# Encoder layer: mixer weights cast in DRAM during the own-tile stage, three key/value buffers, one buffer for a slot's result

**Profiler page.** How to read it: one execution, slowest core, us unless ns; L and a number is a source line. 1 busy time by engine, 2 the same in 40 slices (tenths; PEclk the granted TensorE clock), 3 DMA queues, 4 the chain that set the end, 5 groups by cost and what they waited for, 6 DMA issues and landing times. The chain is left out here.

```text
span 2941.4 us, 64940 instructions; the slowest of 8 cores (2922.7 to 2941.4 us)
## 1 busy us (share of the span) xinstructions
PE 2343.5 (80%) x23997; PEld 1378.6 (47%) x24304; DVE 1778.9 (60%) x2150; ACT 1697.4 (58%) x2357; POOL 820.5 (28%) x1326
## 2 busy tenths in 40 slices
PE   2699994888855678888888877878775569999999
PEld 1455552667751233333334444434443346666666
DVE  0166665234444899999999999879896322222221
ACT  3467763234346788889898878878775322222211
POOL 0167765234464221210102111021132112222222
PEclk9799996898987899999999999999998689999999
DMA  6667633011011222222223334354458621111110
GB/s 217 185 188 202 195 116 102 30 45 37 18 36 36 71 67 95 93 93 102 102 98 117 118 124 140 134 145 131 153 165 183 156 59 42 37 37 37 37 37 23
DMA packets 93957, 294.31 MB, mean 100 GB/s; under 512 B 11344, under 2 KB 23632, under 8 KB 91472
## 3 DMA queue, kind: packets, MB, share of 16 engines
q1 hardware_dynamic: 82576, 262.87, 25.9%
q0 software_dynamic: 11072, 27.27, 5.7%
HBM read 283.67 MB, written 33.69 MB: 108 GB/s over the span
## 5 line engine op out<-in xcount | busy, mean ns | idle before, releaser
L1406 DVE TENSOR_SCALAR_CACHE_REDUCE junk<-score,thr 128x512 uint8<-128x512 f32 (+15 forms) x194 | 912.5, 4703 | 28.9 <-POOL thr L1329 4.6
L1301 ACT ACTIVATE E<-pp 128x1024 bf16<-128x1024 f32 x544 | 557.7, 1027 | 265.2 <-PE pp L1218 252.0
L1299 ACT ACTIVATE E<-pp 128x1024 bf16<-128x1024 f32 x544 | 545.1, 1031 | 19.1 <-PE pp L1202 18.9
L1211 PE MATMUL pp<-qT,KT 64*128 64x128 bf16 x2176 | 218.6, 222 | 173.9 <-DMA KT<-KT_scr 80.8
L1236 PE MATMUL pp<-E,dgw 128*128 128x512 bf16 x1008 | 325.1, 399 | 16.0 <-issue 9.9
L1211 PEld LDWEIGHTS pp<-qT,KT 64*128 64x128 bf16 x2176 | 131.7, 96 | 325.3 <-issue 318.0
L1248 PEld LDWEIGHTS pp<-V,E 128*128 128x128 bf16 x4352 | 197.7, 100 | 157.5 <-issue 81.8
L1558 PE MATMUL pp<-x1T,score 128*128 128x128 bf16 x4096 | 238.6, 221 | 34.5 <-ACT rr L1597 34.5
L1337 POOL TENSOR_SCALAR sst<-sst 128x2 f32<-128x2 f32 x15 | 10.7, 711 | 897.2 <-ACT sjunk L1279 897.2
L1201 PE MATMUL pp<-IKT,iqT 64*128 64x512 bf16 x544 | 213.3, 392 | 53.5 <-ACT E L1299 26.3
L1558 PEld LDWEIGHTS pp<-x1T,score 128*128 128x128 bf16 x4096 | 235.1, 99 | 40.4 <-issue 36.7
(11 more groups left out here) (232 smaller groups left out, 4067.1 us busy)
## 6 DMA issues: line engine op xcount, KB each, us to landing
V<-V_scr SPq DMA_DIRECT2D x136, 520.0 KB, 4.8
KT<-KT_scr SPq DMA_DIRECT2D x136, 512.0 KB, 3.7
xt<-xb SPq DMA_DIRECT2D x64, 512.0 KB, 5.5
stw<-w_in SPq DMA_DIRECT2D x8, 1572.0 KB, 8.1
V_scr<-Vg SPq DMA_DIRECT2D x16, 520.0 KB, 3.0
wa<-w_ada SPq DMA_DIRECT2D x2, 4096.0 KB, 28.1
wab<-w_ada POOLq DMA_DIRECT2D x4, 2048.0 KB, 23.5
KT_scr<-KTg SPq DMA_DIRECT2D x16, 512.0 KB, 3.1
```

The costliest lines, as they stand in the source:

```text
L1211: pe.matmul(bank[:, j * 128:(j + 1) * 128], lhsT=kt_t[0:64, j, kt * 128:(kt + 1) * 128], rhs=q_t[0:64, j, :], start=(j == 0), stop=False, ...
L1299: act.activation(out=E[t % NE][:], in_=TP[t % 2][:], func=AF.Relu).then_inc(a_ev, 1)
L1301: act.activation(out=E[t % NE][:], in_=TP[t % 2][:], func=AF.Exp, scale=0.125).then_inc(a_ev, 1)
L1406: dve.tensor_scalar(out=junk8[:, 0:nk], in0=sc[:, 0:nk], scalar1=t[:, k:k + 1], scalar2=0.0, op0=OP.is_ge, op1=OP.add, accum_out=ct[:, k:k ...
```

**Starting point.**

- three timed runs: 2941.86, 3050.08, 3053.23 us (median 3050.08)
- profiled execution: 2942.94 us
- its span on the slowest core: 2941.4 us (all cores: 2922.7 to 2941.4)
- busy, TensorE / VectorE / ScalarE / GpSimd: 2343.5 / 1778.9 / 1697.4 / 820.5 us
- mean granted TensorE clock: 0.926
- read from / written to DRAM: 283.67 / 33.69 MB

**Reference program.**

```python
# D=1024, B=2, S=8192, 8 heads of 64, top_k=256, chunk 64, D_FF=4096
h = rms_norm(x, g_norm1) * (1.0 + sc1) + sh1
q, k, v, iq, ik, iw, ca, cg = split(h @ w_in)          # q, k normalised per head; rotary on q, k, iq, ik
# block of 128 queries:
rel   = relu(einsum('bthd,bsd->bths', iq_b, ik) * 64 ** -0.5)
score = where(admissible, einsum('bths,bth->bts', rel, iw_b), -inf)
_, idx = top_k(score, 256)
attn  = softmax(q_b . k[idx] * 64 ** -0.5) . v[idx]    # 8 heads
conv  = silu(layer_norm(depthwise_conv31(ca * sigmoid(cg))))
mixed = concat(rms_norm(attn), rms_norm(conv))
x = x + gt1 * (mixed @ w_out)
h2 = rms_norm(x, g_norm2) * (1.0 + sc2) + sh2
x = x + gt2 * (square(relu(h2 @ w_ff1)) @ w_ff2)
```

**Patch.** Three scratch tensors in DRAM hold the weights as bf16. In each of the first 20 steps of the own-tile stage GpSimd issues one DMA from DRAM to DRAM that casts a block of up to 2 MB of float32. The loads of the attention stage take the bf16 copy. Keys and values get three buffers. To make room, `ab` and `mixa` go from two buffers to one each, and the square's unused output goes to `sjunk`, now 512 wide, in place of `ajunk`. The store semaphores of `mixa` stay two.

```diff
+    wo_scr = scr("wo_scr", [D, D])
+    w1_scr = scr("w1_scr", [D, 4 * D])
+    w2_scr = scr("w2_scr", [4 * D, D])
...
+        casts = [(w_out, wo_scr, k, 2) for k in range(0, 8, 2)] + [(w_ff1, w1_scr, k, 1) for k in range(8)] + [(w_ff2, w2_scr, k, 4) for k in range(0, 32, 4)]
+
         def own_pool():
...
             for s in range(NOT + K_END):
+
+                for src, dst, k, m in casts[s:s + 1]:
+                    pool.dma_start(out=dst[k * 128:(k + m) * 128, :], in_=src[k * 128:(k + m) * 128, :]).then_inc(w_cast, 16)
...
-        sjunk = sb(p3, "sjunk", [128, 480], BF16)
+        sjunk = sb(p3, "sjunk", [128, 512], BF16)
...
-        KT3 = ring(p3, "KT3_", 2, [128, 4, 512], BF16)
-        V3 = ring(p3, "V3_", 2, [128, 4, 520], BF16)
+        NKV = 3
+        KT3 = ring(p3, "KT3_", NKV, [128, 4, 512], BF16)
+        V3 = ring(p3, "V3_", NKV, [128, 4, 520], BF16)
...
-        ajunk = sb(p3, "ajunk", [128, 512], BF16)
...
-        ab = ring(p3, "ab", 2, [128, 512], BF16)
-        mixa = ring(p3, "mixa", 2, [128, 4, 128], BF16)
+        ab = sb(p3, "ab", [128, 512], BF16)
+        mixa = sb(p3, "mixa", [128, 4, 128], BF16)
...
         def wait_place(what):
             kind, n = what
+            w_pool.wait_ge(w_cast, 16 * len(casts))
...
-                    pool.dma_start(out=Wok[k], in_=w_out[k * 128:(k + 1) * 128, :]).then_inc(w_ldo, 16)
+                    pool.dma_start(out=Wok[k], in_=wo_scr[k * 128:(k + 1) * 128, :]).then_inc(w_ldo, 16)
...
-                    pool.dma_start(out=W1k[k], in_=w_ff1[k * 128:(k + 1) * 128, :]).then_inc(w_ld1, 16)
+                    pool.dma_start(out=W1k[k], in_=w1_scr[k * 128:(k + 1) * 128, :]).then_inc(w_ld1, 16)
...
-                    pool.dma_start(out=W2f[f], in_=w_ff2[f * 128:(f + 1) * 128, :]).then_inc(w_ld2, 16)
+                    pool.dma_start(out=W2f[f], in_=w2_scr[f * 128:(f + 1) * 128, :]).then_inc(w_ld2, 16)
...
         def kv_load(k):
             n_, g_ = glist[k]
-            if k >= 2:
-                pn, pg = glist[k - 2]
+            if k >= NKV:
+                pn, pg = glist[k - NKV]
                 w_sp.wait_ge(a_con, con_of(("a", pn, 4 * pg + 3)))
-            sp.dma_start(out=KT3[k % 2][:], in_=KT_scr[g_]).then_inc(a_K[k % 2], 16)
-            sp.dma_start(out=V3[k % 2][:], in_=V_scr[g_]).then_inc(a_V[k % 2], 16)
+            sp.dma_start(out=KT3[k % NKV][:], in_=KT_scr[g_]).then_inc(a_K[k % NKV], 16)
+            sp.dma_start(out=V3[k % NKV][:], in_=V_scr[g_]).then_inc(a_V[k % NKV], 16)
...
-                    w_act.wait_ge(a_mst[n % 2], 16 * (n // 2))
-                    act.activation(out=mixa[n % 2][:], in_=PPh[2 * (t % 2)][:, 0:512].rearrange("p (k t) -> p k t", k=4), func=AF.Copy).then_inc(a_ev, 1)
+                    if n >= 1:
+                        w_act.wait_ge(a_mst[(n - 1) % 2], 16 * ((n - 1) // 2 + 1))
+                    act.activation(out=mixa[:], in_=PPh[2 * (t % 2)][:, 0:512].rearrange("p (k t) -> p k t", k=4), func=AF.Copy).then_inc(a_ev, 1)
...
-            if n >= 2:
-                w_pool.wait_ge(a_fill, fill_of(("x", n - 2, 0)))
-            pool.tensor_scalar(out=ab[n % 2][:], in0=attn[n % 2][:], scalar1=t[:, 1:2], scalar2=None, op0=OP.mult).then_inc(a_rs, 1)
+            if n >= 1:
+                w_pool.wait_ge(a_fill, fill_of(("x", n - 1, 0)))
+            pool.tensor_scalar(out=ab[:], in0=attn[n % 2][:], scalar1=t[:, 1:2], scalar2=None, op0=OP.mult).then_inc(a_rs, 1)
```

More of the change, by code:

```diff
@@ L602, in build_nc @@
         mixc = ring(own, "mixc", 2, [128, 4, 128], BF16)
+        w_cast = sem("mixer_weights_cast")
         o_const = sem("own_const_loaded")
@@ L1022, in build_nc @@
         a_q = [sem("qT_loaded%d" % i) for i in range(2)]
-        a_K = [sem("K_loaded%d" % i) for i in range(2)]
-        a_V = [sem("V_loaded%d" % i) for i in range(2)]
+        a_K = [sem("K_loaded%d" % i) for i in range(NKV)]
+        a_V = [sem("V_loaded%d" % i) for i in range(NKV)]
         a_dgw = sem("head_weights_made")
@@ L1175, in att_sp @@
                     w_sp.wait_ge(a_ev, fill_of(("x", n, 0)))
-                    sp.dma_start(out=mix_scr[n][:, 0:4, :], in_=mixa[n % 2][:]).then_inc(a_mst[n % 2], 16)
+                    sp.dma_start(out=mix_scr[n][:, 0:4, :], in_=mixa[:]).then_inc(a_mst[n % 2], 16)
                 n = s - 2
@@ L1205, in pe_fill @@
                 k = gbase[n] + g
-                kt_t, q_t, m_t = KT3[k % 2], qT3[n % 2], Mall[n % 2]
+                kt_t, q_t, m_t = KT3[k % NKV], qT3[n % 2], Mall[n % 2]
                 c0 = g * 512 + kt * 128
                 w_pe.wait_ge(a_q[n % 2], 16 * (n // 2 + 1))
-                w_pe.wait_ge(a_K[k % 2], 16 * (k // 2 + 1))
+                w_pe.wait_ge(a_K[k % NKV], 16 * (k // NKV + 1))
                 for j in range(4):
@@ L1221, in pe_fill @@
                 for pr in range(4):
-                    last = pe.transpose(PPh[2 * (t % 2)][:, pr * 128:(pr + 1) * 128], ab[n % 2][:, pr * 128:(pr + 1) * 128], ident_b[:])
+                    last = pe.transpose(PPh[2 * (t % 2)][:, pr * 128:(pr + 1) * 128], ab[:, pr * 128:(pr + 1) * 128], ident_b[:])
                 last.then_inc(a_fill, 1)
@@ L1240, in pe_consume @@
                 k = gbase[n] + g
-                w_pe.wait_ge(a_V[k % 2], 16 * (k // 2 + 1))
+                w_pe.wait_ge(a_V[k % NKV], 16 * (k // NKV + 1))
                 w_pe.wait_ge(a_fin, 4 * n)
@@ L1248, in pe_consume @@
                         last = pe.matmul(PB[po][:, hc:hc + 65], lhsT=E[t % NE][:, par * 512 + j * 128:par * 512 + (j + 1) * 128],
-                                         rhs=V3[k % 2][:, kt, h * 65:(h + 1) * 65],
+                                         rhs=V3[k % NKV][:, kt, h * 65:(h + 1) * 65],
                                          start=(i == 0 and h % 4 == 0), stop=(i == 4 * ngs[n] - 1 and h % 4 == 3), skip_group_check=True)
@@ L1283, in act_squares @@
             w_act.wait_ge(a_asq, n)
-            act.activation(out=ajunk[:], in_=attn[n % 2][:], func=AF.Square, accum_out=ast[n % 2][:, 0:1]).then_inc(a_asq, 1)
+            act.activation(out=sjunk[:], in_=attn[n % 2][:], func=AF.Square, accum_out=ast[n % 2][:, 0:1]).then_inc(a_asq, 1)
         def att_act():
```

**Outcome.** About level: a run takes 0.41% less time than it did.

The changed kernel takes 2938.24 us in the median of 17 executions, the kernel before 2942.49 us in the median of 17. The ratio of the compared executions is 0.9959, with a 95% interval of 0.9943 to 0.9975. That is 12 us less, between 7 and 17; 2917 us was forecast.

The account below looks back on a forecast made before the run. VectorE's threshold searches bound the middle of the attention stage, later TensorE's chain with stops for key tiles. Sum: 2942 - 30 (attention stage) + 5 (own-tile stage) + 0 (result buffers) = 2917 us, range 2880 to 3035.

Parts of the forecast that it names:

- -30 from the attention stage: Attention stage: TensorE's stops for key tiles shorten by about half, 35 us; some 5 lie under VectorE's time, leaving 30 off.
- +5 from the own-tile stage: Own-tile stage: the added casts fit beside its work, but slower x loads in the first steps may cost 5 us.
- slower x loads during the first steps may cost 5 us.: Own-tile stage: 18.9 MB of casts, about 112 us of all engines, fit beside 419 us; only early x loads slow, 5 us.
- The way to the other side: Own-tile stage: casts crowd x loads, GpSimd's issue holds norm steps; +90 us, 3003 us; slower by over 2% given 0.08.
- a third buffer doesn't move that request: Attention stage, slot changes: first keys are requested behind the query load, so a third key/value buffer leaves that request where it is.
- Mostly at slot changes: Attention stage from 1750 us: TensorE's 13 stops for key tiles, 70.6 us, were placed mostly where one slot follows another.
- The bf16 loads: Attention stage: weights loaded as bf16 read half the bytes, so key stops shorten by about half, 35 us; 30 us off.
- The estimate of half the engine time: Weight loads between 2100 and 2350 us: as bf16, about half of the casting queue's 73 us for 12.31 MB.
- Why the first keys of a slot come late: SyncE, slot changes: the query load precedes the key loads and waits for the last score product of the slot two before.
- VectorE's bound: Middle of the attention stage: VectorE's threshold searches set the pace, busy 191.7 of 200 us; some 5 us of stops hidden.
- The result buffers: Single result buffers give their place back well before the next slot, so going from two to one costs 0.

**Why the prediction was wrong.**

The main cause of the measured outcome: the change takes 54.2 us off the attention stage and puts 30.6 us on the own-tile stage. The first comes from the further key/value buffer and from weight loads of half the DMA time, which leave TensorE 26.6 us of stops in place of 68.1; the second from seven casts issued within 24 us at the start of the stage, beside which x loads took up to 43.0 us. The second is not inherent: with the same casts issued eight steps later, the own-tile stage took 398.6 us in place of 431.9 (401.3 before), and the kernel 0.9818 of the time before, in place of 0.9959.

- **The forecast** was 2917 us, 25 less than before, as -30 from the attention stage and +5 from the own-tile stage. Measured were 12 us less (interval 7 to 17). The range of 2880 to 3035 us held the time; the move was 12 us in place of 25. Both terms were too small, and in the profiled execution, 23 us shorter in the mean of the cores, their errors of 24 and 26 us cancelled: that its sum is so near the forecast is luck.

- **The step that cost the forecast: "slower x loads during the first steps may cost 5 us."** They cost 30.6. The prediction spread 112 us of DMA work over a stage of 419 us and said that it fits. The amount was about right: 103 us with the casts issued eight steps later, 123 us in the changed kernel (31.1% of 395 us). Its place was not looked at. One cast for each step is no pace in a pipeline's nearly empty first steps: seven casts were issued within 24 us, the DMA engines were busy 0.94 of the first 60 us, x loads took up to 43.0 us in place of 8.4, and TensorE did 5.03 us of work in place of 21.29. The way to the other side that the prediction named was in part this one (x loads crowded by the casts, and GpSimd's steps held by their issue, +90 us), so the crowding was seen and its size was put wrong both times; the issue has no part in it that shows, as the same 20 casts issued later left the stage at 398.6 us.

- **The step that failed in the attention stage: "a third buffer doesn't move that request", and so brings nothing.** It is true of the request at a slot's first group, and the later groups were left out. With two buffers the load of a group can only be issued once the group two before it is consumed, so one group is ahead. Before, TensorE stood 37.2 us at later groups and 30.9 at first ones (means of the cores). "Mostly at slot changes" held by place and not by cause: 32 of the 37.2 us were at the last group of a slot, close to the change, but the query load that the prediction blamed doesn't stand ahead of that group's keys. With three key/value buffers and the single result buffers, and neither casts nor bf16 loads, the attention stage took 37.4 us less, ratio 0.9874, and the stops at later groups were gone; on top of the bf16 loads the same buffers gave 26.2 (1447.0 to 1420.8).

- **The bf16 loads: 30 us forecast, 28.0 measured** with the casts and bf16 loads and two buffers. The estimate of half the engine time held: 73 us for 12.31 MB became 40 us for 13.11 MB. The step from there did not: the stops were to shorten by half, 35 us, and shortened by 17 on the slowest core (70.6 to 53.3) and by 22 in the mean (68.1 to 46.3), hardly at all at first groups (30.9 to 29.6). In the mean, 4 us more came from waits for value tiles and 4.5 from TensorE's own work, which took 465.2 us in place of 469.7 at a granted clock of 0.91 in place of 0.90, both later than 850 us into the stage. So the closeness of 28.0 to 30 is in part luck. Nor do the two parts add up: 37.4 and 28.0 apart, 54.2 together, 11 less than the sum, since both shorten the same stops.

- **Why the first keys of a slot come late** was right: the query load, which waits for the last score product of the slot two before, stands ahead of them. With the changed kernel's first two key and value loads of a slot put ahead of it, the stops at first groups went from 26.1 us to 0 and the attention stage from 1420.8 to 1399.8.

- **VectorE's bound** was right: up to slot 9's mask both kernels agree to 0.1 us. The whole gain comes after it. In place of 35 us of stops saved, 5 of them hidden, 42 us were saved (68.1 to 26.6, mean of the cores) and 54 came off the stage. The surplus can be read from the traces, in the mean of the cores and later than 850 us into the stage: TensorE's own work took 457.4 us in place of 469.7 and its waits for value tiles 0.3 in place of 4.4, while its waits for masks and for `ab` grew by 5. The granted clock of this stretch was 0.94 in place of 0.90; TensorE stopped less in it.

- **The result buffers: 0 forecast.** No run has them alone, so what they cost or give is not shown by itself. In the changed kernel ScalarE's writes of `mixa` waited, from 1750 us on, for TensorE alone (13.0 us, against 11.8 before) and never for a store; TensorE's wait for `ab` is 15.8 us, against 14.2.

- **Left open:** the profiled execution is 21.6 us shorter than the one before, and the compared executions 12; those of the changed kernel lie between 2921 and 2940 us, those with the casts eight steps later between 2887 and 2893. In which stage the longer ones lose their time was not seen.

The Trainium skill, "DMA: Bandwidth & Descriptors", section "Queues, rings and completion order", says that a DMA engine goes round between the queues that have work and takes a whole packet from each. The turns themselves are not recorded here; what the records show goes with it. In the changed kernel a cast moved 32 KB at a time, in 3.1 us at the median over the own-tile stage and 4.4 us between 465 and 525 us, where a row of 4 KB of an x load took 0.16 us. During the x load of 27.6 us, 96 of the large records (on average six for each engine, 4.6 us each, 27.5 us in sum) and 148 of the rows were served; during that of 43.0 us, 128 (eight for each engine, 4.4 us each, 35 us in sum) and 507. So the load waits behind a few large transfers on each engine. That their size is what counts, and not the bytes outstanding, was not isolated. The same page, "Issuing engines are not separate DMA queues", states that DMAs of SyncE and GpSimd run on the same 16 engines; the x loads of SyncE, at 43.0 us beside GpSimd's casts and 8.4 at most without them, agree.

**What to carry to other kernels.**

Background DMA that fits a stage by its sum still needs a pace: in a software pipeline, tie it to work that really takes time, and keep it away from the filling steps, where the engines' first inputs are loaded and the issuing engine runs ahead. Sort the stops for a load by their position in the loop before you say what a further buffer is worth: stops inside a slot ask for depth, stops at its first group for another order of the requests. A slot's last group belongs to the first kind here, although it stands close to the change. When two parts of a change have opposite signs, run each alone; the sum hid a kernel that is 1.8% faster.

**What the runs showed of the hardware.**

A DMA that casts float32 to bf16 took about as much engine time as its source bytes ask for: 73 us of all engines for 12.31 MB written into SBUF from twice as many bytes (0.34 MB of source for each us), where the bf16 copy took 40 us for 13.11 MB (0.33). The DRAM-to-DRAM casts, issued in the later steps, took 103 us for 18.88 MB, 0.18 MB/us, as the casting loads did (12.31 MB in 73 us, 0.17 MB/us), so the writes to DRAM were no further cost. Crowded together in the first steps, the same casts took 123 us. The median value load of the whole execution took 4.8 us before and 5.6 in the changed kernel, 5.3 with two buffers and bf16 loads, and 4.8 again with three buffers and the keys ahead of the query load; so the third buffer by itself does not make it longer.
